# Prefix tokens in groups of 384, 384 and 128 in place of 256, 256, 256 and 128

**Trace summary.** The page is one execution under the profiler, slowest core; times in us unless marked ns, Lnnn a source line. Parts: engine busy times, 40 slices in busy tenths (PEclk is TensorE's granted clock), DMA queues, the critical chain, the costliest instruction groups (busy, mean ns, idle before and its releaser), DMA issues.

```text
span 366.8 us, 6888 instructions; the slowest of 8 cores (364.5 to 366.8 us)
## 1 busy us (share of the span) xinstructions
PE 359.1 (98%) x3022; PEld 349.5 (95%) x3022; DVE 132.3 (36%) x255; ACT 121.5 (33%) x231; POOL 42.9 (12%) x62
## 2 busy tenths in 40 slices
PE   8999999999999999999999999999999999999994
PEld 6799999999999999999999989999999999999993
DVE  0884898968847021214102115101112111201113
ACT  1976959888754142201211072221000000010000
POOL 0000050002048900000000020230000000000010
PEclk9999999999999999999989999999999999999999
DMA  7997390301778931160301999999998887878201
GB/s 176 316 330 253 106 293 6 114 2 51 249 274 235 281 120 50 52 172 2 116 0 45 247 316 348 331 291 322 314 318 299 270 288 257 289 245 289 98 2 61
DMA packets 12430, 71.78 MB, mean 196 GB/s; under 512 B 1520, under 2 KB 2160, under 8 KB 5488
## 3 DMA queue, kind: packets, MB, share of 16 engines
q1 hardware_dynamic: 11952, 70.34, 60.3%
q0 software_dynamic: 160, 0.79, 0.5%
q10 hardware_dynamic: 288, 0.20, 0.2%
HBM read 69.98 MB, written 1.34 MB: 194 GB/s over the span
## 4 chain that ended last, share of the span: by engine, by line
PE 95%; DMA 2%; DVE 1%; ACT 0%; issue 0%; SPq 0%; DVEq 0%; ACTq 0%
PE ps L1675 22%; PE ps L1278 12%; PE ps L1279 12%; PE ps L1280 12%; PE ps L1309 11%; PE ps L1692 11%; PE ps L1647 4%; DMA raw<-in_A 2%; PE ps L1518 2%; PE ps L1327 1%; PE ps L1528 1%; PE ps L1357 1%; PE ps L1612 1%; PE ps L1623 0%; PE ps L1574 0%; PE ps L1338 0%
## 5 line engine op out<-in xcount | busy, mean ns | idle before, releaser
L1675 PE MATMUL ps<-hx,raw 128*128 128x136 f32 x704 | 81.9, 279 | 0.0
L1675 PEld LDWEIGHTS ps<-hx,raw 128*128 128x128 f32 x704 | 81.7, 190 | 0.0
L1278 PE MATMUL ps<-x_hi,res_hi 128*128 128x256 f32 x144 | 41.7, 290 | 0.5 <-DVE res_lo L870 0.5
L1309 PE MATMUL ps<-hl,raw 128*128 128x136 f32 x352 | 42.0, 280 | 0.0
L1309 PEld LDWEIGHTS ps<-hl,raw 128*128 128x128 f32 x352 | 41.2, 190 | 0.2 <-issue 0.2
L1692 PE MATMUL ps<-hid,raw 128*128 128x136 f32 x352 | 40.9, 279 | 0.0
L1692 PEld LDWEIGHTS ps<-hid,raw 128*128 128x128 f32 x352 | 40.8, 190 | 0.0
L1279 PE MATMUL ps<-x_lo,res_hi 128*128 128x256 f32 x144 | 40.7, 283 | 0.0
L1280 PE MATMUL ps<-x_hi,res_lo 128*128 128x256 f32 x144 | 40.7, 283 | 0.0
L1278 PE MATMUL ps<-kt_hi,t_hi 128*128 128x384 f32 x112 | 39.0, 349 | 0.0
L1279 PE MATMUL ps<-kt_lo,t_hi 128*128 128x384 f32 x112 | 38.2, 341 | 0.0
(11 more groups left out here) (256 smaller groups left out, 489.1 us busy)
## 6 DMA issues: line engine op xcount, KB each, us to landing
raw<-in_F SPq DMA_DIRECT2D x22, 1024.0 KB, 10.1
raw<-in_D SPq DMA_DIRECT2D x8, 1024.0 KB, 6.4
raw<-in_V SPq DMA_DIRECT2D x4, 1024.0 KB, 6.6
raw<-in_S SPq DMA_DIRECT2D x8, 512.0 KB, 5.6
raw<-in_G SPq DMA_DIRECT2D x4, 1024.0 KB, 9.4
raw<-in_O SPq DMA_DIRECT2D x4, 1024.0 KB, 17.6
raw<-in_T SPq DMA_DIRECT2D x8, 448.0 KB, 4.5
raw<-in_R SPq DMA_DIRECT2D x3, 1024.0 KB, 11.4
```

What stands on the lines that cost most here:

```text
L1278: mm(out, a_hi, b_hi, start=first, stop=False, skip_group_check=shared)
L1309: last = mm(tile_ps(name, t), w[:, k, P * t:P * (t + 1)], acts[:, k, :], start=k == 0, stop=k == KD - 1)
L1675: last = mm(ps[:, bank + 2 * e + t, 0:N], w[:, k, P * t:P * (t + 1)], hx[:, k], start=k == 0, stop=k == KD - 1)
```

**Timings so far.**

| | before |
|---|---|
| median of 3 runs | 368.33 us (367.99 to 369.43) |
| profiled execution | 368.59 us, span 366.8 us on the slowest core |
| TensorE matmul busy | 359.1 us (98%) |
| VectorE busy | 132.3 us (36%) |
| ScalarE busy | 121.5 us (33%) |
| chain that ended last | TensorE 95%, DMA 2% |
| TensorE's waits up to 110 us | 1.1, 0.9 and 0.5 us: for the constant ones, the first unit, the first weight parts |

**Task.**

```python
h = rmsnorm(x, norm_mix)
p = h @ w_in                              # columns split among the head groups
# group A, 4 heads of 64 keys: gated linear attention
log_a = log_sigmoid(lra @ w_a2 + b_a) / 16
oa, sa = chunk_gated_linear(qa * 64**-0.5, ka, va, log_a, s_gla)
# group B, 4 heads of 128 keys: HGRN2
f = lb + (1 - lb) * sigmoid(fb)
ob, sb = chunk_gated_linear(silu(qb), 1 - f, ib, log(f), s_hgrn)
# both: S_t = diag(a_t) S_{t-1} + k_t v_t^T ; o_t = S_t^T q_t
o = concat(head_rmsnorm(oa) * silu(ga), head_rmsnorm(ob) * silu(gb))
x = x + o @ w_o
x = x + (silu(h2 @ w1) * (h2 @ w3)) @ w2  # h2 = rmsnorm(x, norm_ffn), hidden width 2816
y = rmsnorm(x, norm_final)
```

**Patch.** The prefix is cut into groups of 384, 384 and 128 tokens. A tile of 384 columns takes a PSUM bank for itself, so the gate tiles of a group take banks 0 to 3, its key tiles banks 4 and 5, the low-rank rows bank 6, the spread scales bank 7 and the decay products banks 6 and 7. Transposed keys take pairs of banks of their own list. The first columns and key weights come in four units of two contraction steps instead of two units of four, and are split a step at a time. The first low-rank product stands behind the gate tiles, not between them. The row units are loaded in three pieces instead of four. Many SBUF buffers have new places. Three of the seven tiles of 128 tokens are turned after the first own projection instead of one. The work on ScalarE and VectorE is the same per column and stands in a new order.

```diff
-NT = [256, 256, 256, 128]
+NT = [384, 384, 128]
+TURN_BANKS = [6, 4, 6, 2, 5, 2, 5]
-UNITS = [("A", 0, 2048), ("A", 1, 2048), ("W", 1, 2048), ("W", 2, 2048), ("X", 1, KD * NT[1]), ("R", 0, 2048), ("R", 1, 2048),
-         ("X", 2, KD * NT[2]), ("X", 3, KD * NT[3]), ("R", 2, 2048)]
+FIRST_K = 2
+A_WORDS = FIRST_K * (WIDE + 256)
+UNITS = [("A", i, A_WORDS) for i in range(KD // FIRST_K)] + [("W", 1, 2048), ("W", 2, 2048), ("R", 0, 3 * D)]
+UNITS += [("X", i, KD // 2 * WIDE) for i in range(2)] + [("R", 1, 3 * D), ("X", 2, KD * NT[2]), ("R", 2, D)]
...
@@ ScalarE: the order of its program
+            rows(0)
+            split_x_hi(0)
+            split_x_hi(1)
+            spread_read(0)
...
+            gates(0)
+            low_rank_gate(0)
+            wide_decays(0)
+            rows(1)
+            narrow_decays(0)
+            spread_read(1)
+            split_x_hi(2)
...
+            rows(2)
+            gates(1)
+            low_rank_gate(1)
+            spread_read(2)
+            wide_decays(1)
+            turned(0)
...
@@ VectorE: the order of its program
+            gate_keys(0)
+            wide_scans(0)
+            narrow_scans(0)
+            diagonals(1)
+            decayed_keys(0)
+            gate_columns(1)
+            low_rank_rows(1)
+            split_lo(U["X", 2])
...
@@ TensorE
-            for half in range(2):
-                pe.wait_ge(*landed(U["A", half]))
-                last = low_rank_half(ps[:, 3, 0:NT[0]], first_views(half)[0], half)
...
+            for k in range(KD):
+                pe.wait_ge(first_lo, 2 * k + 2)
+                for s in range(2):
+                    key_tile(0, 0, s, ps[:, s], [k])
...
+            pe.wait_ge(lr_done, 1)
+            low_rank(0)
             pe.wait_ge(lo_done, split_count(U["W", 2]))
+            key_tile(0, 2, 0, ps[:, 4])
+            spread_scales(0)
+            key_tile(0, 2, 1, ps[:, 5]).then_inc(pe_a, 1)
+
+            pe.wait_ge(u_done, 1)
+            for half in range(2):
+                pe.wait_ge(lo_done, split_count(U["X", half]))
+                key_tile(1, 0, 0, ps[:, 0], range(KD // 2 * half, KD // 2 * (half + 1)))
+            decay_rows(0)
+            key_tile(1, 0, 1, ps[:, 1])
+            key_tile(1, 1, 0, ps[:, 2])
+            key_tile(1, 1, 1, ps[:, 3]).then_inc(pe_b, 1)
+            pe.wait_ge(za_act, 1)
+            spread_scales(1)
+            low_rank(1)
+            pe.wait_ge(ka_done, 1)
+            key_tile(1, 2, 0, ps[:, 4])
+            decay_rows(1)
+            key_tile(1, 2, 1, ps[:, 5]).then_inc(pe_a, 1)
+            spread_scales(2)
...
+            last_tile(0)
+            pe.wait_ge(za_act, NB - 1)
+            turn(0)
+            last_tile(1)
+            pe.wait_ge(ka_done, NB - 1)
+            turn(1)
+            last_tile(2)
+            pe.wait_ge(rs_act, NB)
+            last_tile(3)
+            turn(2)
+            pe.wait_ge(trl_done, 2)
+            last_tile(4)
+            pe.wait_ge(c_done, 1)
+            last_tile(5)
+            last_tile(6)
+            pe.wait_ge(c_done, HB)
+            turn(3)
+            pe.wait_ge(trl_done, 3)
             decay_rows(NB - 1)
 
             pe.wait_ge(hl_done, 1)
             own_unit("Q0", U["Q", 0], hl)
...
+            turn(4)
             own_unit("Q1", U["Q", 1], hl)
+            turn(5)
             own_unit("Q2", U["Q", 2], hl)
             own_unit("V0", U["V", 0], hl)
-            turn_block(NB - 1)
+            turn(6)
```

More of the change, by code:

```diff
@@ L51 @@
 GATE_NORM = 16.0
-NT = [256, 256, 256, 128]
-OFF = [0, 256, 512, 768]
+NT = [384, 384, 128]
+OFF = [0, 384, 768]
 NB = len(NT)
+WIDE = NT[0]
 TILES = PRE // P
@@ L113, in place @@
     kind, i, words = UNITS[u]
-    first = HALF_SLOT if kind == "S" else 0
-    return SLOT[kind, i], first, first + words
+    if (kind, i) in EARLY:
+        first = EARLY[kind, i]
+    else:
+        first = SLOT_AT[SLOT[kind, i]] + (HALF_SLOT if kind == "S" else 0)
+    return first, first + words
 def slot_uses(u):
-    slot = place(u)[0]
-    return [q for q in range(u) if place(q)[0] == slot]
+    return [q for q in range(u) if SLOT.get(UNITS[q][:2], -1) == SLOT[UNITS[u][:2]]]
 def replaced(u):
-    _, a, b = place(u)
+    a, b = place(u)
     out, left = [], [(a, b)]
-    for q in slot_uses(u)[::-1]:
-        _, c, d = place(q)
+    for q in range(u)[::-1]:
+        c, d = place(q)
         if any(c < y and x < d for x, y in left):
@@ L218, in build @@
         ones_t = ones[:, 0:P]
[L220 to L223, removed]
         kt_hi = at(KT, "kt_hi", [P, TILES, KC], F32R)
         kt_lo = at(KT + TILES * KC, "kt_lo", [P, TILES, KC], F32R)
[L226 to L235, removed]
+        own_sq = at(XH + 6528, "own_sq", [P, KD, N])
+        hl_flat = hl[:].rearrange("p k n -> p (k n)")
+        rsb = [hl_flat[:, WIDE * i:WIDE * (i + 1)] for i in range(2)]
+        dg = [at(KT + 2 * KC, "dg0", [P, WIDE])[:], at(KT + 2 * KC + WIDE, "dg1", [P, WIDE])[:],
+              hl_flat[:, 2 * WIDE:2 * WIDE + NT[2]]]
+        early = {q: at(first, f"early_{q[0]}{q[1]}", [P, UNITS[U[q]][2]]) for q, first in EARLY.items()}
+        slots = [at(first, f"slot{s}", [P, 2048]) for s, first in enumerate(SLOT_AT)]
+        x0_hi, x0_lo = (at(XH + KD * WIDE * e, f"x0_{e}", [P, KD, WIDE], F32R) for e in range(2))
+        x1_hi, x1_lo = (at(KT + TILES * KC * e + 3 * KC, f"x1_{e}", [P, KD, WIDE], F32R) for e in range(2))
+        c_hi, c_lo = (at(XH + KD * NC3 * e, f"c_{e}", [P, KD, NC3], F32R) for e in range(2))
         t_hi = [at(XH + 1792 * s, f"t_hi{s}", [P, TILES * P], F32R) for s in range(2)]
@@ L336, in raw_of @@
         def raw_of(u):
-            slot, a, b = place(u)
-            return raw[slot][:, a:b]
+            kind, i, words = UNITS[u]
+            if (kind, i) in EARLY:
+                return early[kind, i][:]
+            first = HALF_SLOT if kind == "S" else 0
+            return slots[SLOT[kind, i]][:, first:first + words]
         def landed(u):
             kind, i, _ = UNITS[u]
+            if (kind, i) in EARLY:
+                return early_ld[kind, i], 16
             if kind in "TS":
@@ L370, in split_count, with first_views @@
             return 2 * SPLIT.index(u) + half + 1
-        def first_views(half):
-            return [raw[half][:, 1024 * e:1024 * (e + 1)].rearrange("p (k n) -> p k n", k=KD // 2) for e in range(2)]
+        def first_views(a):
+            x, w = early["A", a][:, 0:FIRST_K * WIDE], early["A", a][:, FIRST_K * WIDE:]
+            return [v.rearrange("p (k n) -> p k n", k=FIRST_K) for v in (x, w)]
         def by_k(u, k):
@@ L382, in x_parts, with x_half, x_by_k @@
                 return c_hi[:, :, 0:NT[i]], c_lo[:, :, 0:NT[i]]
-            return [x[i % 2][:].rearrange("p (k n) -> p k n", k=KD) for x in (x_hi, x_lo)]
+            return ((x0_hi[:], x0_lo[:]), (x1_hi[:], x1_lo[:]))[i]
+        def x_half(i, half):
+            n = KD // 4 if i < 2 else KD // 2
+            first = KD // 2 * i if i < 2 else 0
+            return slice(n * half, n * (half + 1)), slice(first + n * half, first + n * (half + 1))
+        def x_by_k(i):
+            return by_k(U["X", i], KD // 2 if i < 2 else KD)
         def consumed(u):
@@ L419, in load @@
                     if UNITS[q][0] == "X":
[L420 to L423, removed]
+                        sp.wait_ge(*low_rank_read(1 if UNITS[q][1] < 2 else 2))
+                if (kind, i) == ("T", 0):
+                    sp.wait_ge(pe_tr, TILES)
+                    sp.wait_ge(lnf_act, NB + 1)
+                    sp.wait_ge(rso_act, 1)
+                if kind in "OFD" and 5 <= SLOT[kind, i] < 10 and not [q for q in slot_uses(u) if UNITS[q][0] in "OFD"]:
                     sp.wait_ge(pe_m, KD)
@@ L429, in source @@
                 return (xstream if kind in "AXTR" else wstream)[kind + str(i)].rearrange("(p w) -> p w", p=P)
[L431 to L436, removed]
+            for u in range(len(UNITS)):
+                if u == U["R", 0]:
+                    sp.dma_start(con[:], consts).then_inc(con_ld, 16)
                 if u == U["R", 1]:
+                    sp.dma_start(wa2[:], wa2_in).then_inc(wa2_ld, 16)
                     sp.dma_start(xo[:], x_own).then_inc(xo_ld, 16)
@@ L584, in key_weight, with first_parts @@
                 return nc.scalar.activation(res_hi[:, i, k], src, ACT.Copy, scale=pv[:, V_GMIX + k:V_GMIX + k + 1])
[L586 to L594, removed]
+            def first_parts(a):
+                act.wait_ge(*landed(U["A", a]))
+                x, w = first_views(a)
+                for e in range(FIRST_K):
+                    k = FIRST_K * a + e
+                    nc.scalar.activation(x0_hi[:, k], x[:, e], ACT.Copy).then_inc(first_hi, 1)
+                    key_weight(0, k, w[:, e]).then_inc(first_hi, 1)
             def split_hi(u, which=range(2)):
@@ L611, in split_hi, with split_x_hi @@
                     nc.scalar.activation(parts(u)[0][:, c], raw_of(u)[:, c], ACT.Copy).then_inc(hi_done, 1)
```

(215 more changed lines are left out.)

348 lines of the change are left out of this document (130 added, 218 removed), and 2 rows, old and new, of the table GROUPS.

**Estimate beforehand.** TensorE was taken to bound the stretch where the prefix's keys are made. The terms 3.1 + 2.3 - 0.5 - 2.7 gave 2.2 us less, so 366.1 us, range 363.6 to 369.0.

**Outcome.** The kernel needs nearly the same time, 0.4% more.

The changed kernel takes 369.97 us in the median, the kernel before 368.48 us (17 runs each): a ratio of 1.004, 95% interval 1.003 to 1.005. It is slower by 0.4%. The median lies 3.9 us above the predicted 366.1, outside the range. The profiled execution took 369.42 us, against 368.59. In some executions of these kernels the cores of one die run disturbed, at a lower clock: the medians given are of all executions, but every ratio, range and count leaves the disturbed executions out (which leaves a single one in two of the experiments), and where single cores are compared, they are of an undisturbed die.

The account below looks back on a forecast made before the run.

Parts of the forecast that it names:

- the earlier start: At the first key matmul: first unit shrinks from 1.05 to 0.66 MB, start moves from 11.14 to near 8.8 us, 2.3 us less.
- Less matmul time: Key stage on TensorE: two groups of 144 matmuls at 0.173 us replace three at 0.123, 3.1 us less.
- Waits of the longer stages: TensorE waits about 1 us before the second group's scale spread, 1 to 2.5 before the first transposes; together some 2.7 us.
- Gaps of 0.5 us while loads, splits and matmuls run level: After the earlier start: all three need about 1.05 us per contraction step, so some 0.5 us is lost.
- Behind the keys: After the prefix's keys are made: nothing changes for TensorE.
- The forecast way to a slower kernel: VectorE and ScalarE, 80 to 90% busy from 40 to 100 us, fall behind: about 370 us; chance of slower 0.12.

**Why the prediction was wrong.**

**The main cause.** The changed kernel is slower because VectorE, at the head of its program, waits for the low-rank weights, and the first key matmul waits behind it. The change moved the small vectors (18 KB) from SyncE's queue to the head of ScalarE's. So the 64 KB of low-rank weights were issued behind them, while four units of 0.66 MB went out on SyncE's queue, and landed 6.9 to 9.1 us after their issue, where the kernel before had them in 2.2 to 3.1. The first unit was there by 7.5 us on every core, the first key matmul came at 9.4 to 11.6 us, and on three cores TensorE's clock fell to half for some 3.4 us. With that one VectorE instruction put behind the first splits, and all else as changed, the kernel took 366.71 us, 0.9947 of the kernel before, against 1.004 with it in front: 0.93%, 3.4 us. The other way round, the kernel before with nothing changed but that the small load goes to ScalarE's queue, ahead of the low-rank weights, took 373.07 us, a ratio of 1.0111; there TensorE's own first product waits for those weights, so the price is higher.

**The step that failed: the earlier start.** The prediction took the smaller first unit to bring the first key matmul from 11.14 to about 8.8 us, worth 2.3 us. The estimate of the unit's landing, near 7 us, was right (5.7 to 7.5 us), and so was the start that it allows: 8.1 to 9.1 us once nothing else stood in front. What failed was to follow one load only. VectorE's first split stands behind three loads, and in the same change one of the two small ones had gone to the other's queue, ahead of it. On the slowest core the term came to -0.5 us (11.60 after 11.14), and the fall of the clock took about 1.5 us more: from the first key matmul to the second value unit that core needs 98.2 us, one that kept its clock 96.7. With 21 warming matmuls (on constants, ahead of the first key matmul) in place of 13 the clock held on every core, and the kernel took 368.93 us, level with the kernel before, with the start still late.

**Less matmul time: right in kind, too large.** The prediction had 0.173 us for 384 columns against 0.123 for 256, 3.1 us in all. The 0.173 holds in the key stage too. The 0.123 was a mean over a stretch that begins behind a low-rank product, in the kernel before:

```profile
46.31 0.32 PE ps L1278
46.63 0.12 PE ps L1279
```

From 46.63 to 55.14 us the 71 matmuls that are left need 0.120 us each. Such a longer first matmul comes a few times in either kernel and not with every column, so it does not scale as the prediction had it. Added up from start to start over the traces, the matmuls of these key and gate tiles took 53.1 us before and 50.7 us after (core 5, which kept its clock): 2.4 us less, not 3.1. From the first key matmul to the second value unit, such a core needs 96.7 us where the kernel before needs 97.7, so 1.0 us of the 2.4 is left. The wait ahead of the first transposes takes 0.9 us, the low-rank products 0.3, small differences the rest. The prediction missed that the first low-rank product also moves behind the first key matmul: it now stands there whole (1.43 us), where before only its second half (0.57 us) did. The later ones, one fewer, give back 0.6 us.

**Waits of the longer stages: right in kind, too large.** Forecast were waits of TensorE of about 1 us ahead of the second spread of scales and 1 to 2.5 us ahead of the first transposes, 2.7 us together. The first never came; the second was 0.9 us on all cores. With the first transposes put behind one more tile the wait was gone, and the kernel took 0.9976 of the kernel before (0.9958 to 0.9994); of the 2.4 us between it and the changed kernel the trace accounts for 1.1. The rest goes with fewer cores that lost their clock (mean of 0.990 or lower on 3 of 40 cores, against 51 of 128), which the move does not explain and which stays open.

**Gaps of 0.5 us while loads, splits and matmuls run level.** Too small for the slowest core: with the scaling put behind the first splits, TensorE waited 1.7 us there in three pieces, the longest (1.1 us) for the second unit of the first columns and key weights, 0.3 us for the second weights.

**Behind the keys: as forecast.** From the second value unit to the end both kernels need 257.8 to 257.9 us on their slowest cores. Within that stretch some cores of either kernel lose about 1.5 us to a lower clock (256.3 us without it); what sets it off was not found.

**The forecast way to a slower kernel** (VectorE and ScalarE fall behind, and three stage changes cost 2 to 3 us each) is not what happened: behind the start, one wait of 0.9 us was all. That its 370 us meets the measured 369.97 is luck.

**What to carry to other kernels.**

Before you count on an earlier start, list everything that the first useful instruction of each engine stands behind, in program order, small loads too, and see which queue each of them is issued on and what is in flight beside it. Here an instruction on a small late load, at the head of VectorE's program, kept VectorE from its first split for 2.7 us on the slowest core; behind the first splits VectorE did not wait for the same load at all. When idle time just ahead of a TensorE stretch grows, read the granted clock core by core: here three of eight cores lost it, and the slowest core, which sets the time, was one of them.

**What the runs showed of the hardware.**

- A load of 64 KB took 2.1 to 3.1 us from issue to landing when it was issued at 0.76 us, 0.4 us ahead of the first large unit. Issued at 1.17 us, behind the small vectors and 0.4 us behind the first large unit, it took 6.9 to 12.1 us: 6.9 to 10.2 with units of 0.66 MB on the other queue, 9.6 to 12.1 with units of 1 MB. A queue without large loads did not get this small load through quickly.
- While both queues had work, they moved nearly the same number of pieces (the profile's DMA packets, for these loads one for each partition, besides some tiny ones), whatever their size. In the kernel before with the small vectors issued first on ScalarE's queue (q10; SyncE's is q1), slowest core, 4.5 to 9.5 us (pieces, MB, share of 16 engines):

```profile
q1 hardware_dynamic: 182, 1.36, 92.3%
q10 hardware_dynamic: 183, 0.05, 5.1%
```

- Read so, a small load waited for about as many large pieces as it has small ones. As an estimate from these rows, the 256 pieces of the two small loads let 256 large pieces pass, which at 330 GB/s (the second slice of the changed kernel's page) take 4.0 us at 5 KB each (units of 0.66 MB) and 6.4 us at 8 KB (units of 1 MB). Measured on the mean of eight cores, the low-rank weights needed 5.4 and 8.3 us more than in the kernel before.
- The Trainium skill, "DMA: Bandwidth & Descriptors", section "Queues, rings and completion order", says that each DMA engine takes turns between queues and leaves one only after a whole packet, some 9 to 17 descriptors. As an estimate from that page and this trace: 9 to 17 pieces of 5 KB at a sixteenth of 330 GB/s take 2.2 to 4.2 us. The 3.1 us between the landings of the small vectors and the low-rank weights (7.15 and 10.23 us on the slowest core) lie in that range; how many pieces a turn has, no row here shows.
- In the changed kernel's profile the clock fell after waits of 1.8 to 2.9 us and did not after 1.6 us or less. In the kernel before with the small vectors moved, a wait of 2.1 us passed without a fall and one of 2.2 us did not, so no sharp bound can be read from these waits.
